# Tokens loaded in tile order, vectors as columns, slabs ahead of half the modulation blocks, one head of each pair normalised on GpSimd

## What was changed

The host lays the tokens out as `tiles`, partition by partition in tile order, so that five transfers with 8 KB per partition bring what ten with 4 KB per partition did. The parameter vectors, loaded before with one 4-byte element per descriptor, are laid out by the host as columns. The three slabs of weights of the first pair are loaded after four `ada` blocks and not after eight. The `ada` blocks are dealt out 5, 5, 5, 5, 4, 4, 4 to the first seven pairs (4, 4, 4, 4, 4, 3, 3 before), and 8 to the last (14 before). The second head of each pair is divided by its sums on GpSimd, with the next pair's table at tile 5.

```diff
@@ -205,7 +205,7 @@
         NG, QT = 2 * NMOD * D // GC, GC // CW4
         ABUF = 4
         UNITS = NT
-        BLOCKS = (4, 4, 4, 4, 4, 3, 3)
+        BLOCKS = (5, 5, 5, 5, 4, 4, 4)
         STEPS = PAIRS * UNITS
         PW = 256
         NP = N // PW
@@ -258,10 +258,8 @@
                 elif t // 2 < BLOCKS[h]:
                     second.append(("ada", KD + sum(BLOCKS[:h]) + t // 2))
             else:
-                n = KD + sum(BLOCKS) + t + min((t + 1) // 2, 4)
-                first.append(("ada", n))
-                if t % 2 == 0 and t < 8:
-                    second.append(("ada", n + 1))
+                if t < KD:
+                    first.append(("ada", KD + sum(BLOCKS) + t))
             return first, second
 
         def attention(hT, OT):
@@ -292,7 +290,7 @@
                 ab_in = [sem(f"ada_bias{k}") for k in range(2)]
                 aw_used, m_ready = sem("ada_used"), sem("mod_ready")
                 m_out = [sem(f"mod_out{k}") for k in range(2)]
-                x_in = [sem(f"x_in{n}") for n in range(NT)]
+                x_in = [sem(f"x_in{n}") for n in range(NT // 2)]
                 sum_ok, sqrt_ok, rs_ok, dg_ok, tr_ok, ev_ok = (sem(x) for x in ("b_sum", "b_sqrt", "b_rs", "b_diag", "b_tr", "b_ev"))
                 mc_ok, col_ok, ha_ok, hv_ok = sem("mod_cols"), sem("cols"), sem("mod_act"), sem("mod_dve")
                 sl_in = [sem(f"sl_in{m}") for m in range(3)]
@@ -300,10 +298,10 @@
                 tb_in = [sem(f"tab_in{b}") for b in range(2)]
                 tb_ok, b_in, b_ok = sem("tab_ok"), sem("bq_in"), sem("bq_ok")
                 s_ok, low_ok, exp_ok, inv_ok, pn_ok = sem("scores"), sem("low"), sem("exp"), sem("inv"), sem("normed")
+                pg_ok = sem("normed_pool")
                 pt_ok, pa_ok, pd_ok, o_ok, on_ok = sem("pT_ps"), sem("pT_act"), sem("pT_dve"), sem("o_ps"), sem("o_out")
 
                 abv = A["ada_b"].rearrange("l n -> (l n)").rearrange("(o g j c) -> j g o c", o=1, g=NG, j=QT)
-                xv = A["x"][0].rearrange("(r c k) d -> c r k d", r=ROWS, c=NTL)
                 S = [banks(2 * j, 2) for j in range(2)]
                 PT, PT4 = [PS[:, 4 + j, :] for j in range(2)], PS[:, 6, 0:2 * P].rearrange("p (j c) -> p j c", j=2)
                 O = PS[:, 6, 2 * P:3 * P]
@@ -331,15 +329,15 @@
                             sp.dma_start(tab[h % 2][:, :, :], A["tables"][2 * h:2 * h + 2].rearrange("j p w -> p j w")
                                          ).then_inc(tb_in[h % 2], 16)
 
-                        sp.dma_start(cond[:, 0, :], A["c"].rearrange("o (k p) -> p (o k)", p=P)).then_inc(c_in, 16)
-                        sp.dma_start(cond[:, 1, :], A["c_ctx"].rearrange("(k p) -> p k", p=P)).then_inc(c_in, 16)
-                        for n in range(NT):
-                            src = xv[n] if n < NTL else A["ctx"][0, (n - NTL) * P:(n - NTL + 1) * P, :]
-                            sp.dma_start(xt[n], src).then_inc(x_in[n], 16)
-                        for n in range(KD):
+                        sp.dma_start(cond[:, :, :], A["cond"]).then_inc(c_in, 16)
+                        for n in range(0, NT, 2):
+                            sp.dma_start(flat(OT[:, :, :])[:, n * D:(n + 2) * D], A["tiles"][:, n * D:(n + 2) * D]).then_inc(x_in[n // 2], 16)
+                        for n in range(ABUF):
                             ada(n)
                         for m in range(3):
                             load_slab(0, m)
+                        for n in range(ABUF, KD):
+                            ada(n)
                         load_table(0)
                         load_table(1)
                         for m in range(3):
@@ -395,12 +393,21 @@
                         rest = ys_d[2 * EXPERTS * STRIP:, :].rearrange("(p i) (q c) -> p (i q) c", p=P, c=QD)
                         part = rest.shape[1] // (PAIRS // 2)
 
-                        for h in range(PAIRS):
+                        def table(h):
                             g.wait_ge(tb_in[h % 2], 16 * (h // 2 + 1))
                             if h % 2:
                                 g.dma_start(rest[:, h // 2 * part:(h // 2 + 1) * part, :],
                                             expand(zero[:, :], (1, part))).then_inc(cl_ok, 16)
                             g.tensor_scalar(flat(tab[h % 2][:, :, :]), flat(tab[h % 2][:, :, :]), -1.0, None, ALU.mult).then_inc(tb_ok, 1)
+
+                        table(0)
+                        for i in range(STEPS):
+                            h, t, b = i // UNITS, i % UNITS, i % 2
+                            x = prob[b][:, 1, start(t):640]
+                            g.wait_ge(inv_ok, 2 * i + 2)
+                            g.tensor_scalar(x, x, inv[:, b, 1:2], None, ALU.mult).then_inc(pg_ok, 1)
+                            if t == 5 and h + 1 < PAIRS:
+                                table(h + 1)
                         g.wait_ge(tb_ok, PAIRS)
                         g.wait_ge(cl_ok, 16 * PAIRS // 2)
 
@@ -420,9 +427,9 @@
 
                         bias_rows(0)
                         bias_rows(1)
-                        a.dma_start(ncol[:, :], A["norm_g"][0, 0, :].rearrange("(k p) -> p k", p=P)).then_inc(n_in, 16)
-                        a.dma_start(bq[:, :, :], A["na_b_qkv"][0].rearrange("(m h p) -> p m h", p=P, m=3)).then_inc(b_in, 16)
-                        a.wait_ge(c_in, 32)
+                        a.dma_start(ncol[:, :], A["norm_cols"][0, 0]).then_inc(n_in, 16)
+                        a.dma_start(bq[:, :, :], A["qkv_cols"]).then_inc(b_in, 16)
+                        a.wait_ge(c_in, 16)
                         a.activation(flat(th[:, :, :]), flat(cond[:, :, :]), ACT.Tanh, scale=0.5).then_inc(c_th, 1)
                         a.wait_ge(k_id, 3)
 
@@ -505,7 +512,7 @@
                         v.tensor_scalar(flat(csil[:, :, :]), flat(csil[:, :, :]), 0.5, None, ALU.mult).then_inc(c_si, 1)
 
                         def squares(n):
-                            v.wait_ge(x_in[n], 16)
+                            v.wait_ge(x_in[n // 2], 16)
                             v.tensor_tensor_reduce(junk, xt[n], xt[n], 1.0 / D, 0.0, ALU.mult, ALU.add, ss[:, n:n + 1]).then_inc(sum_ok, 1)
                             v.wait_ge(sum_ok, n + 1)
 
@@ -586,8 +593,9 @@
                                 x = prob[b][:, j, start(t):640]
                                 v.wait_ge(exp_ok, 2 * i + j + 1)
                                 v.reciprocal(inv[:, b, j:j + 1], sums[:, b, j:j + 1]).then_inc(inv_ok, 1)
-                                v.wait_ge(inv_ok, 2 * i + j + 1)
-                                v.tensor_scalar(x, x, inv[:, b, j:j + 1], None, ALU.mult).then_inc(pn_ok, 1)
+                                if j == 0:
+                                    v.wait_ge(inv_ok, 2 * i + 1)
+                                    v.tensor_scalar(x, x, inv[:, b, 0:1], None, ALU.mult).then_inc(pn_ok, 1)
 
                         def result(i):
                             h, t, b = i // UNITS, i % UNITS, i % 2
@@ -709,7 +717,7 @@
                             if i:
                                 pe.wait_ge(on_ok, i)
                             for j in range(2):
-                                pe.wait_ge(pn_ok, 2 * i + j + 1)
+                                pe.wait_ge(pg_ok if j else pn_ok, i + 1)
                                 lo = start(t)
                                 for x in range(len(own)):
                                     to = PT[j][:, x * P:(x + 1) * P] if x < 4 else PT4[:, j, :]
@@ -1514,11 +1522,11 @@
                     @block.sync
                     def _(sp):
                         def params():
-                            sp.dma_start(lam[:, :, :], A["lru_lambda"][0].rearrange("d (k p) -> p d k", p=P)).then_inc(p_in, 16)
-                            sp.dma_start(bin_[:, :, :], A["lru_b_in"][0].rearrange("(m k p) -> p m k", p=P, m=2)).then_inc(p_in, 16)
-                            sp.dma_start(cw[:, :, :], A["lru_conv_w"][0].rearrange("w (k p) -> p w k", p=P)).then_inc(p_in, 16)
-                            sp.dma_start(cb[:, :], A["lru_conv_b"][0].rearrange("(k p) -> p k", p=P)).then_inc(p_in, 16)
-                            sp.dma_start(bg[:, :, :], A["lru_b_gate"][0].rearrange("d g (k p) -> p (d g) k", p=P)).then_inc(p_in, 16)
+                            sp.dma_start(lam[:, :, :], A["lambda_cols"]).then_inc(p_in, 16)
+                            sp.dma_start(bin_[:, :, :], A["b_in_cols"]).then_inc(p_in, 16)
+                            sp.dma_start(cw[:, :, :], A["conv_w_cols"]).then_inc(p_in, 16)
+                            sp.dma_start(cb[:, :], A["conv_b_cols"]).then_inc(p_in, 16)
+                            sp.dma_start(bg[:, :, :], A["b_gate_cols"]).then_inc(p_in, 16)
 
                         def load(b, first):
                             if not first:
@@ -1777,9 +1785,8 @@
         sems[0].close()
 
 
-_INS = ["x", "c", "ctx", "c_ctx", "ada_w", "ada_b", "norm_g", "na_b_qkv", "na_w_o", "na_b_o",
```

(31 more changed lines are left out.)

## The program it belongs to

```python
for i in range(DEPTH):
    mod_l = jnp.split(jax.nn.silu(c) @ ada_w[i] + ada_b[i], N_MOD, axis=-1)
    mod_c = jnp.split(jax.nn.silu(c_ctx) @ ada_w[i] + ada_b[i], N_MOD, axis=-1)
    hl = modulate(rmsnorm(xl, norm_g[i, 0]), sh1, sc1)
    hc = modulate(rmsnorm(xc, norm_g[i, 0]), csh1, csc1)
    if i == 0:
        # 16 heads of 64; a query sees a clamped 8x16 window of the grid and all context keys
        # s = q k^T * scale + bias;  p = softmax(s);  o = p v
        ol, oc = neighbourhood_attention(hl, hc, na_w_qkv, na_b_qkv, na_rpb, na_w_o, na_b_o, True)
    else:
        # gelu(hl W_y + b) * (forward scan + backward scan of gated conv(hl W_x + b)), then W_o
        ol, oc = rglru_mixer(...)
    xl = xl + gt1 * ol
    ...
    xl = xl + gt2 * hier_moe(...)      # 32 experts in 4 groups, top 2 of one group
return rmsnorm(xl, final_g)
```

## Baseline

| | |
|---|---|
| median of 3 runs | 2968.98 us (2968.65 to 2972.07) |
| profiled execution | 2965.23 us, span 2963.5 us, granted TensorE clock 0.937 |
| busy over the span | PE 2611.4 us (88%), PEld 61%, DVE 39%, ACT 28%, POOL 14% |
| 0 to 60 us | PE 31.43, DVE 28.13, ACT 16.94 us busy, 303 GB/s |
| 60 to 110 us | PE 47.99 of 50 us busy |
| 300 to 400 us (attention steps) | PE 98.41, DVE 47.25, ACT 26.88, POOL 8.71 us busy |
| 700 to 800 us (into the last pair) | PE 92.10, DVE 49.69 us busy, granted clock 0.97 |
| group of DVE's modulation of `hT`, 0 to 120 us | 20 of 128x256, mean 1187 ns |
| 1720 to 1740 us (start of the recurrence) | PE 12.16 of 20 us busy |

### One profiled run, no edit

How to read it: one execution, slowest core, us unless ns; L and a number is a source line. 1 busy time by engine, 2 the same in 40 slices (tenths; PEclk the granted TensorE clock), 3 DMA queues, 4 the chain that set the end, 5 groups by cost and what they waited for, 6 DMA issues and landing times. The chain is left out here.

```text
span 2963.5 us, 68818 instructions
## 1 busy us (share of the span) xinstructions
PE 2611.4 (88%) x28080; PEld 1818.5 (61%) x28081; DVE 1146.5 (39%) x2430; ACT 838.4 (28%) x1842; POOL 405.2 (14%) x518
## 2 busy tenths in 40 slices
PE   6999999999879749999999489999959599999990
PEld 4888787887535437777777344444425477777770
DVE  5244544444544322222222545546453422222225
ACT  3122222222200003333333424334410033333333
POOL 2000101001011012222222300000011022222222
PEclk8999999999989869999999689999979699999995
DMA  8221323212472367999999530000062699999995
GB/s 281 107 84 58 133 78 113 84 44 106 143 256 90 144 259 312 417 416 397 416 417 374 199 71 29 28 28 28 0 250 92 254 362 417 416 416 416 416 392 177
DMA packets 165507, 646.15 MB, mean 218 GB/s; under 512 B 52920, under 2 KB 65208, under 8 KB 110096
## 3 DMA queue, kind: packets, MB, share of 16 engines
q1 hardware_dynamic: 122928, 541.50, 47.0%
q0 software_dynamic: 17984, 57.16, 5.5%
q10 hardware_dynamic: 24480, 45.85, 4.2%
HBM read 579.87 MB, written 64.57 MB: 217 GB/s over the span
## 5 line engine op out<-in xcount | busy, mean ns | idle before, releaser
L1229 PE MATMUL PS<-wt,xT 128*32 128x256 f32 x13056 | 752.2, 381 | 33.0 <-DVE xT L1396 20.0
L1229 PEld LDWEIGHTS PS<-wt,xT 128*32 128x32 f32 x13056 | 516.5, 110 | 228.9 <-issue 41.7
L1244 PE MATMUL PS<-wt,hidT 128*32 128x256 f32 x6528 | 395.5, 379 | 3.5 <-ACT y L1137 3.5
L1137 ACT ACTIVATE y<-PS 32x256 f32<-32x256 f32 x816 | 306.3, 375 | 304.2 <-PE PS L1244 295.6
L1396 DVE STREAM_TRANSPOSE xT<-xg 128x256 f32<-128x256 f32 x206 | 91.8, 445 | 671.5 <-PE PS L1229 654.1
L1244 PEld LDWEIGHTS PS<-wt,hidT 128*32 128x32 f32 x6528 | 258.8, 110 | 97.3 <-issue 4.4
L673 PE MATMUL PS<-hT,slab 128*128 128x256 f32 x1280 | 294.7, 384 | 13.9 <-ACT hT L464 8.9
L673 PEld LDWEIGHTS PS<-hT,slab 128*128 128x128 f32 x1280 | 238.9, 191 | 50.3 <-issue 14.2
L1082 POOL DMA_INDIRECT xg<-h_d,ib x212 | 207.8, 980 | 171.5 <-POOL ib L1079 171.5
L476 ACT ACTIVATE prob<-prob,low 128x640 f32<-128x640 f32 (+2 forms) x160 | 117.6, 735 | 330.7 <-DVE low L573 305.0
L1129 ACT ACTIVATE u<-PS 128x128 f32<-128x128 f32 x206 | 57.3, 278 | 483.9 <-PE PS L1229 479.4
(11 more groups left out here) (224 smaller groups left out, 2633.7 us busy)
## 6 DMA issues: line engine op xcount, KB each, us to landing
wt<-in_w SPq DMA_DIRECT2D x256, 1024.0 KB, 16.1
wt<-in_w2s SPq DMA_DIRECT2D x128, 1024.0 KB, 15.2
aw<-in_ada_w SPq DMA_DIRECT2D x48, 1024.0 KB
ys_d<-y ACTq DMA_DIRECT2D x204, 128.0 KB
slab<-in_slabs SPq DMA_DIRECT2D x24, 512.0 KB, 3.3
tab<-in_tables SPq DMA_DIRECT2D x8, 1408.0 KB, 6.6
ys_d<-zero POOLq DMA_DIRECT2D x4, 2560.0 KB, 12.4
x_d<-x_p ACTq DMA_DIRECT2D x18, 512.0 KB, 5.0
```

The source lines that it names most:

```text
L1137: ins = a.activation(y[rows, q * QD:q * QD + QD], PS[STRIP * q:STRIP * q + STRIP, DOWN, 0:QD], ACT.Copy)
L1229: mm = t.matmul(PS[32 * g:32 * g + 32, UP, 0:QD], xT[:, k * 32:k * 32 + 32], wt[b][:, q, c * 1024 + g * QD:c * 1024 + g * QD + QD], start= ...
L1244: mm = t.matmul(PS[32 * g:32 * g + 32, DOWN, 0:QD], hT_[:, k * 32:k * 32 + 32], wt[b][:, q, c * 1024 + g * QD:c * 1024 + g * QD + QD], sta ...
```

## Forecast, written ahead of the run

Bounds: TensorE waiting on loads and modulation until 60.5 us, then TensorE itself. Terms 8.5 - 6 + 5 + 2 + 0.5 + 0.5 = 10.5 us, less 1 for returning waits: 2959.5 us, between 2951 and 2967.

## Measured

The kernel needs nearly the same time, 0.29% less.

The changed kernel took 2959.73 us (median of 8, 2958.04 to 2960.64) beside 2967.93 us (8, 2965.73 to 2972.07) for the kernel before on the same chip: 8.2 us less, ratio 0.9971 with an interval of 0.996 to 0.9981. The profiled execution took 2960.29 us with a span of 2958.5.

The account below looks back on a forecast made before the run.

Parts of the forecast that it names:

- The start: Before the first projection: an earlier last ada block and a shorter wait after the modulation columns, together 8.5 us gained.
- the blocks: Pair steps: six ada blocks moved out of the last pair cost 6 us; that pair gives back 5, its last store 2.
- the division: Pair steps: taking the second head's division (0.71 us per step) off DVE gains 0 to 2 us, say 0.5.
- the recurrence: In the recurrence, TensorE's 7.8 us wait is for weights, not vectors; perhaps 0.5 us gained.
- the second half of this term: Of 8.87 us before the first projection, ACT's bias-vector wait goes, DVE's four 1.19 us modulations remain: 3 us gained.
- The first half of the term: Loads at the start: faster tokens, less what the earlier slabs give back, land the last ada block 5 to 6 us earlier.
- The step's reading of the two rates: Loads at the start: tokens move at about 245 GB/s until 22 us, the blocks behind them at about 405.
- The loss of 4 us from the slabs ahead of half the blocks: Loads at the start: 1.57 MB of slabs, now ahead of half the ada blocks, give back 4 us.
- the 2 us for the last store: Last pair: its last store no longer delays the final copy, gaining another 2 us.
- The reason given: Pair steps: DVE's saved work leaves an engine that is half idle, while transposes still wait for slower GpSimd.
- The price of GpSimd: Pair steps: GpSimd's division of 640 elements takes 0.83 us, from its table rate of 7.3 us for 5632.
- The strongest case against: GpSimd's division behind table and clearing transfer delays transposes, lowers the clock, 2 us a last-pair step: 2972 us; slower: chance 0.06.

## Review

### Why the prediction was right in size and wrong in its mechanism

The kernel was forecast at 2959.5 us and took 2959.73. The sum came out; several of its terms did not. That it came out to 0.2 us is luck: 9.5 us less than a median of three runs at 2968.98 were forecast, and the eight runs beside the changed kernel have their median at 2967.93, so the gain was 8.2 us. The start gave 1 us less than forecast, the blocks cost 2 us where they were to bring 1, and the division and the recurrence brought nothing.

**The main cause.** The kernel is 8.2 us faster because TensorE starts its first projection earlier, and this has two parts, neither of which gives the whole alone. The tokens, laid out in tile order and moved in five transfers with 8 KB per partition, come at about 415 GB/s and not 245; with this alone put back the changed kernel took 2965.55 us, 5.8 more. And GpSimd no longer changes the sign of a second table (7.3 us, behind a clearing transfer whose issue takes 1.5) while DVE modulates `hT`; with this put back, and DVE dividing both heads as before, the kernel took 2967.62 us, as slow as the kernel before, with the first projection at 62.9 us and not 54.3. With DVE dividing both heads but the tables left at their new place it took 2959.26 us, so the division has no part in it. The table's move made alone in the kernel before gave 4 us (2963.95 beside 2967.9). In the one trace of the kernel before, the first projection waited 8.87 us for ACT, which had the bias vector only at 58.10 us; after the change it came 6.2 us earlier. The rest of the 7.5 us gained by the first scores is a wait of 1.5 us for DVE behind the first projection, as its last modulation started at 74.1 us and not at 58.8.

**The start, forecast at 8.5 us, gave 7.5 by the first scores, for another reason.** The step that failed is the second half of this term. The prediction read DVE's modulations as 1.19 us each, took them as they were, and gave 3 us to the bias vector that ACT had waited for. But 1.19 us is a mean over twenty instructions, eighteen of 0.4 us and two that stood still, for 7.6 and 8.9 us. DVE's first ones before the change, of which the first projection needs four, were not among the slow:

```profile
L553 DVE TENSOR_SCALAR hT<-hT,gcol,scol x6: 404/405/411, 52.3 to 53.9; 128x256 f32<-128x256 f32 x6
```

So the whole 8.87 us was ACT's wait for the bias vector. What went was 2.3 us: 6.61 remained, now for DVE, because the earlier loads had moved GpSimd's first table operation from 55.1 to 45.6 us, ahead of the modulations and no longer behind the first of them. In the changed kernel one modulation takes 4.7 us:

```profile
L560 DVE TENSOR_SCALAR hT<-hT,gcol,scol x20: 396/402/4735, 48.3 to 58.8; 128x256 f32<-128x256 f32 x20
```

It starts inside GpSimd's table operation (45.60 to 52.93 us) and ends with it. With that operation held back, all twenty took 0.41 us, the first projection started at 51.9 behind a wait of 2.87 us, and the time was 2955.99 us, 3.7 less. With all vectors loaded the old way in the changed kernel the cost was 0.7 us (2960.39), since DVE came later than the bias vector anyway. The Trainium skill says this of the pair of ports that DVE and GpSimd share (page "SBUF — State Buffer", section "Who interferes with whom"): when DVE works in a mode that uses two ports, whichever of the two engines issues first holds the pair for its whole instruction and the other fully blocks, and `tensor_scalar` is among the operations that can enter such a mode. The stalls of 4.7, 7.4 and 8.9 us on instructions of 0.4 us, gone when GpSimd is quiet, agree; that DVE worked in such a mode is not shown by a trace.

**The loads.** The first half of the term was forecast at 5 to 6 us for the last `ada` block. It came 4.6 us earlier (42.0 after 46.6). Of the two parts, the faster tokens were worth 7.1 us (49.2 with the tokens alone loaded as before), and the slabs in front cost 2.9 (39.1 with the slabs alone behind all blocks). The step's reading of the two rates was right, 245 GB/s for the tokens and 405 behind them, and the rate of the first slices rose to 415. The loss of 4 us from the slabs ahead of half the blocks was forecast on the last block; with the old order of the slabs the first projection still started at 54.3 us, because the table operation caught DVE's fourth modulation, and the kernel took 2957.31 us. So in the profiled execution the slabs in front were no loss to TensorE: what the other order would have saved, the wait behind the table operation took. Two of that order's six runs took 2951.43 and 2952.39 us, some 5 us below the other four, so in some executions the slabs in front may cost that; these two have no trace.

**The blocks, forecast as 6 us lost, 5 us and 2 us given back, so 1 us gained, cost some 2 us.** From the first scores to the last q and k piece the changed kernel lost 4.6 us and the last pair gave 4.1 back. Dealt out as before, the changed kernel took 709.5 us from the first scores to the last values and not 711.5, and 2956.55 us in all. The failed part is the 2 us for the last store: the wait of 3.93 us behind it was only moved two tiles ahead, to where there was still work to do. ACT issues the store and only then copies the probabilities: the issue started at 826.16 us before and at 809.80 after. PE before, then after, then after with the blocks dealt out as before, in the last pair:

```profile
828.03 1.12 PE L726 MATMUL PS<-probT,V 128*64 128x128 f32 x8 [3.93 <-ACT probT L482]
```

```profile
812.61 1.98 PE L734 MATMUL PS<-probT,V 128*64 128x128 f32 x16 [4.32 <-ACT probT L489]
817.67 1.12 PE L734 MATMUL PS<-probT,V 128*64 128x128 f32 x8 [0.88 <-ACT probT L489]
```

```profile
809.32 1.09 PE L736 MATMUL PS<-probT,V 128*64 128x128 f32 x16
...
818.68 1.12 PE L736 MATMUL PS<-probT,V 128*64 128x128 f32 x8 [3.93 <-ACT probT L491]
```

After the moved wait TensorE was granted the lower level of its clock: 1.00 from 805 to 810 us, 0.59 from 810 to 815, 0.50 from 815 to 820, and the sixteen matmuls of one tile took 1.98 us and not 1.09. With the blocks dealt out as before it was 1.00 until 815 us. That this is the 2 us is likely but was not shown apart from the blocks themselves: with DVE dividing both heads the clock was 0.80 and 0.84 in the same two stretches, and the steps took 0.7 us less (710.8 and not 711.5).

**The division, forecast at 0.5 us, is 0 within the scatter**: 711.5 us from the first scores to the last values with it, 710.8 without. The reason given was right in that TensorE was the limit; no wait of TensorE for GpSimd shows between 110 and 830 us. The price of GpSimd was too low: 0.83 us for 640 elements were forecast from 7.3 us for a table of 5632, but the table operation has 2816 elements per partition, which gives 1.66 us by the same rule, and the trace has 1.88 us:

```profile
L408 POOL TENSOR_SCALAR prob<-prob,inv x80: 924/1884/1887, 114.1 to 817.9; 128x640 f32<-128x640 f32 x48, 128x512 f32<-128x512 f32 x16, 128x256 f32<-128x256 f32 x16
```

The 0.71 us of DVE's division was again a mean with stalls in it: undisturbed it took 0.55 us for 640 elements. The strongest case against, that this would hold up the transposes, did not come: in the last pair TensorE's waits on the copied probabilities stayed at 13 us, 12.9 after and 13.4 before.

**The recurrence, forecast at 0.5 us, gave nothing to be seen.** The wait for the weights is 7.8 us in both traces.

**What stays open.** Of the 7.0 us gained at the last values the profiled executions keep 5.0 at the end, while the medians differ by 8.2. Some 2 us are lost between the first matmul of the projection block and that of the recurrence, 891.7 us before and 893.9 after; in all ten traces this stretch takes 890.6 to 894.2 us, so it says nothing of the change. The kernel before scatters by 6.3 us over the eight runs beside the changed kernel, and the changed one by 2.6; the start of the kernel before has three waits within a few microseconds of each other. That the scatter comes from this race is likely but was not shown. That the tokens are faster for their order in memory, and not for longer rows, follows from the slabs in the same trace (4 KB rows in order at 394 GB/s), but no run changed the order alone. Nor was it shown how much of the second table's cost is its clearing transfer's.

### What to carry to other kernels

When a group's mean is well above what its shape should take, look at the minimum, median and maximum of its instructions before the mean is used as a price: a few long ones say that something holds the engine. Look then for what GpSimd does in the same microseconds, and put its long operations where DVE has nothing on TensorE's path. A load that is made faster moves all that is released by it, so ask which operation of another engine it will newly meet.

### What the runs showed of the hardware

- A DVE `tensor_scalar` of 128x256 float32 in SBUF takes 0.40 us, but 3.7 to 7.6 us in nine traces when it starts during a GpSimd `tensor_scalar` of 128x2816 (7.33 us); it ends within 0.2 us of that operation. Two that started while GpSimd issued a clearing transfer (1.52 us), with a table operation behind it, took 8.9 us and ended with the table operation. In the steps of the kernel before, each of the six table operations held one division, for 1.3 to 6.2 us in place of 0.55, without a cost that shows, since TensorE had other work.
- GpSimd takes 1.88 us to scale 640 float32 elements per partition by a value for each partition, 0.92 us for 256, and 7.33 us to scale 2816 by a constant. All three lie on one line, 0.28 us and 2.5 ns per element, so the two kinds of factor cost the same here.
- Tokens gathered by tile in transfers of 512 KB with 4 KB rows moved at 231 to 251 GB/s, laid out in tile order in five of 1 MB with 8 KB rows at 407 to 426. Weights in order, also in 512 KB with 4 KB rows, moved at 394 in the kernel before.
- A vector of 12 KB loaded by 4-byte elements beside bulk loads took 42.6, 47.5 and 53.7 us to land in three runs, and as columns 10.6.
- After a wait of 4.32 us in the last pair TensorE's granted clock fell from 1.00 to 0.59 and 0.50 in the next stretches of 5 us, and sixteen matmuls of 128x128 took 1.98 us and not 1.09.
